# An encoder block on eight cores: attention output by residues, the softmax inverses at another place, gate units ahead of the last of them, and work moved between VectorE, ScalarE and GpSimd

## The chip, the cores and the metric

The kernel runs on one Trainium2 chip, on all 8 cores; each core computes one of the 8 sequences of the batch, and the cores exchange nothing. The metric is the device time in microseconds of the slowest core.

## The reference, cut to what matters

```python
h = rmsnorm(x, norm1_w)                       # x: (8, 2048, 1024)
q, k, v, conv_in, gate_logits = split(h @ w_in)
q = partial_rope(rmsnorm(q), cos, sin); k = partial_rope(rmsnorm(k), cos, sin)   # 3 groups x 8 heads x 64
for g, (window, dilation) in enumerate(((128, 1), (512, 4), (2048, 16))):
    outs[g], lses[g] = dilated_window_attention(q[:, :, g], k[:, :, g], v[:, :, g], dilation, 64)
attn = sum(softmax(lses) * outs)              # = sum of exp(s) v over the groups / sum of exp(s)
y_a = attn @ w_o_attn
u = a * sigmoid(b)                            # a, b = split(conv_in), 512 channels
u = silu(layernorm(depthwise_conv(u, width 31)))
y_b = u @ w_pw_conv
x = x + (sigmoid(gate_a) * y_a + sigmoid(gate_b) * y_b) @ w_out
x = x + (silu(gt) * up) @ w_ffn_out           # gt, up = split(rmsnorm(x) @ w_ffn_in), 2816 wide
```

A position attends to positions of its own residue modulo the dilation. In group 2 (dilation 16) a tile of 128 positions holds exactly one residue.

## The kernel before, in words

Everything is written out by hand: each of the five engines has one program (`sync`, `tensor`, `scalar`, `vector`, `gpsimd`), its order is the order of the code, and semaphores (`wait_ge`) tie them together. Weights arrive as float32 and are cast to bf16 by the loads, which GpSimd's queue issues; SyncE's queue issues the loads of x, the copies that turn the convolution's data, and the stores.

Stages, in order of time. (1) The first rms norm and the projection of the convolution's input, for four blocks `b` of 512 positions; `w_u` comes in four loads `uw0` to `uw3`, x in `x0a`, `x0`, `x1`, `x2`, `x3`. (2) Attention: a list `ENT` of NE = 50 entries (group, tile): 17 of group 0, 17 of group 1, 16 of group 2; 48 of them have keys (`HASK`, counted by `KI`). All engines run a software pipeline over `n`. In iteration `n` TensorE projects k of entry n, computes the scores of m = n-2 (half 1, then half 0), projects v of n-1 and q of n+1, transposes q of n and k of n-1 into one PSUM bank (`tbank`), and multiplies the weights by v (`weigh`, L337) for m, half 1 and then half 0. ScalarE squares q and k for their norms, takes the root (`rms`: L616, L618), copies v (L657) and takes the exp of the scores (`expo`, L628) of both halves. VectorE evacuates the transposes (L864 for q, L869 for k), sums the squares, scales q and k, masks, and adds the weighed values up in `acc` (`add_up`). GpSimd rotates (`rope`, L1073 to L1076) and masks one half in groups 0 and 1.

For an entry of group 2 the sum goes to one of three buffers `fb` instead; half the columns of each hold the sum of the exponentials. ScalarE turns it into its inverse by two Ln and one Exp (L674, L675, L677; called an inverse below) in the single buffer `rd`, and GpSimd multiplies by it twice (L1124, L1126), 64 partitions and 512 elements each, and stores into `attn4`, at the columns of residue t, that is at a stride of 16. `at_fin` counts these products. ScalarE's next inverse waits for them.

(3) 64 gate units: unit v = 4i + tb is 8 matmuls of gate chunk i for position block tb (L347), and a sigmoid on ScalarE (L702) into `gt`. The first four run at the pipeline's end. Their banks are v % 4, so a unit waits for the sigmoid of the fourth before it. Between them TensorE runs the convolution by Toeplitz matrices that VectorE builds (`toeplitz`, L893), in four quarters c0 to c3 in the order that `GORDER` sets; VectorE adds the bias (L898), ScalarE squares, GpSimd casts (L1142), TensorE sums. Then the layer norm: per quarter `cc`, four VectorE operations on 128 x 2048 float32 (`ln_rows`, L930 to L935; all operands in SBUF), a sigmoid on ScalarE (`ln_sig`, L689, placed behind the gate units 31, 36, 42 and 48), and a product (`ln_mult`, L940, counted by `ln_u`). SyncE turns each quarter with 16 copies (L247, `ucT`). The loads of `woa` and `wpw` go out when `ln_u` is 4.

(4) `merge`: per 128 output channels and block, 4 matmuls on the attention (L488) and 4 on the convolution (L494), two gate products on VectorE (L962, L964), a sum on GpSimd (L1171). `project_out`: 8 matmuls (L519), residual on VectorE (L981), square on ScalarE (L720), and a matmul that sums the squares (`n2_sum`, L505), one unit behind. (5) The feed-forward, L547, L550 and L566.

## Time and profile before

| | us |
|---|---|
| the two runs shown: median; lowest; highest | 1328.01; 1263.36; 1392.66 |
| the profiled execution | 1263.84 |
| its spans, cores 0 to 7 | 1253.0 to 1262.3 |
| granted TensorE clock, mean per core | 0.981 to 0.986 |
| busy on the slowest core: TensorE, VectorE, ScalarE, GpSimd | 1143.6, 625.5, 426.8, 386.1 |

The profile is that of core 3, the slowest of its execution. Its times are microseconds from the start of the span. Busy TensorE means matmuls in flight. What an engine's idle time costs is seen only from who waits for it; the chain of what ended last follows that back from the end.

### The profile page before, as it was taken

The numbers are of one execution on the slowest core, as the hardware profiler recorded it, in microseconds if no ns is written. First come the engines' busy times: TensorE is split into PE (matmuls) and PEld (weight loads), VectorE is DVE, ScalarE is ACT, GpSimd is POOL, SyncE is SP. The second block draws the span as 40 slices with busy tenths as digits, with TensorE's granted clock in tenths as the row PEclk, the third lists the DMA queues.
The fourth block names the chain that finished last, engine by engine and source line by source line (L and its number), as shares of the span: only waits on it lengthen the run. The fifth ranks groups of instructions, "written<-read, shape, count | busy, mean of one in ns | idle before, by whom it ended". The sixth has DMA issues, their size and how long they took to land.

```text
span 1262.3 us, 19882 instructions; the slowest of 8 cores (1253.0 to 1262.3 us)
## 1 busy us (share of the span) xinstructions
PE 1143.6 (91%) x6352; PEld 553.7 (44%) x6352; DVE 625.5 (50%) x886; ACT 426.8 (34%) x757; POOL 386.1 (31%) x499
## 2 busy tenths in 40 slices
PE   4999999999987766499978998899999999999998
PEld 1344554555554444255433443344444444444443
DVE  5445677777875555545916565422133112331135
ACT  4545655565555554445430222211100111001100
POOL 1005766666647777632005332000000010000000
PEclk9999999999999999799998999999999999999999
DMA  7943302300200000321455227632210233000015
GB/s 181 217 70 51 62 14 43 61 2 1 36 8 1 1 2 1 49 32 25 73 98 104 68 68 156 119 68 51 50 25 1 51 57 61 17 1 1 1 67 200
DMA packets 39539, 69.16 MB, mean 55 GB/s; under 512 B 19984, under 2 KB 20624, under 8 KB 37136
## 3 DMA queue, kind: packets, MB, share of 16 engines
q0 software_dynamic: 11808, 38.34, 18.8%
q1 hardware_dynamic: 27632, 29.56, 8.3%
q8 instruction: 55, 0.90, 0.3%
q14 instruction: 44, 0.36, 0.1%
HBM read 93.64 MB, written 8.39 MB: 81 GB/s over the span
## 4 chain that ended last, share of the span: by engine, by line
PE 71%; POOL 8%; DMA 5%; DVE 5%; ACT 4%; issue 4%; SPq 2%; ACTq 0%; DVEq 0%; POOLq 0%
PE ps_all L302 13%; PE ps_all L547 12%; PE ps_all L566 12%; PE ps_all L550 12%; DMA arena<-xb 4%; PE ps_all L347 3%; POOL arena L1126 3%; POOL arena L1124 3%; PE ps_all L519 3%; PE ps_all L337 2%; SPq L247 2%; PE ps_all L494 2%; PE ps_all L488 2%; PE ps_all L290 2%; DMA arena<-w_u 2%
## 5 line engine op out<-in xcount | busy, mean ns | idle before, releaser
L302 PE MATMUL ps_all<-arena 128*128 128x512 bf16 x1112 | 269.3, 387 | 2.6 <-DVE arena L851 2.6
L1006 DVE TENSOR_TENSOR arena<-ps_all,arena 128x512 bf16<-128x512 f32 x88 | 60.8, 691 | 238.0 <-PE ps_all L550 237.3
L731 ACT ACTIVATE arena<-ps_all 128x512 f32<-128x512 f32 x88 | 52.5, 597 | 357.8 <-PE ps_all L547 357.8
L302 PEld LDWEIGHTS ps_all<-arena 128*128 128x128 bf16 x1112 | 122.9, 120 | 102.5 <-issue 18.2
L547 PE MATMUL ps_all<-arena 128*128 128x512 bf16 x704 | 167.6, 381 | 0.0
L550 PE MATMUL ps_all<-arena 128*128 128x512 bf16 x704 | 166.3, 379 | 0.0
L566 PE MATMUL ps_all<-arena 128*128 128x512 bf16 x704 | 152.4, 379 | 0.0
L347 PE MATMUL ps_all<-arena 128*128 128x512 bf16 x480 | 106.1, 384 | 11.7 <-ACT arena L702 11.7
L851 DVE TENSOR_TENSOR arena<-ps_all,arena 128x512 bf16<-128x512 f32 x98 | 67.7, 691 | 87.5 <-ACT arena L618 87.5
L1028 DVE TENSOR_TENSOR arena<-ps_all,arena 128x512 f32<-128x512 f32 x96 | 66.4, 691 | 85.7 <-PE ps_all L566 85.7
L547 PEld LDWEIGHTS ps_all<-arena 128*128 128x128 bf16 x704 | 69.2, 98 | 84.0 <-issue 1.9
L566 PEld LDWEIGHTS ps_all<-arena 128*128 128x128 bf16 x704 | 68.9, 98 | 83.1
L550 PEld LDWEIGHTS ps_all<-arena 128*128 128x128 bf16 x704 | 68.9, 98 | 83.1
L1176 POOL DMA_DIRECT2D arena<-w_fi x22 | 11.7, 533 | 296.3 <-PE ps_all L550 264.4
L1073 POOL TENSOR_TENSOR arena<-arena 128x128 f32<-128x128 bf16 x98 | 49.8, 508 | 119.3 <-DVE arena L851 116.1
L628 ACT ACTIVATE arena<-ps_all 128x1024 bf16<-128x1024 f32 (+1 forms) x96 | 84.1, 876 | 1.5 <-PE ps_all L318 1.3
L337 PE MATMUL ps_all<-arena 128*128 128x128 bf16 x640 | 48.7, 219 | 33.6 <-DVE arena L1037 29.4
L347 PEld LDWEIGHTS ps_all<-arena 128*128 128x128 bf16 x480 | 47.2, 99 | 69.9 <-issue 15.1
L1037 POOL TENSOR_TENSOR arena<-arena,cm_sb 128x1024 bf16<-128x1024 bf16 x32 | 68.0, 2124 | 0.0
L1037 DVE TENSOR_TENSOR arena<-arena,cm_sb 128x1024 bf16<-128x1024 bf16 (+1 forms) x64 | 48.6, 759 | 37.5 <-ACT arena L628 37.5
L844 DVE TENSOR_REDUCE arena<-arena 128x8 f32<-128x512 bf16 x98 | 66.3, 676 | 1.7 <-ACT arena L666 1.2
L616 ACT ACTIVATE arena<-arena,cf_sb 128x8 f32<-128x8 f32 x98 | 29.3, 299 | 101.6 <-DVE arena L844 101.2
(138 smaller groups left out, 1410.6 us busy)
## 6 DMA issues: line engine op xcount, KB each, us to landing
arena<-w_fi POOLq DMA_DIRECT2D x22, 512.0 KB, 5.2
arena<-w_a POOLq DMA_DIRECT2D x9, 1024.0 KB, 12.5
arena<-xb SPq DMA_DIRECT2D x32, 256.0 KB, 3.7
outT<-arena SPq DMA_DIRECT2D x32, 256.0 KB, 2.2
arena<-xb SPq DMA_DIRECT2D x3, 2048.0 KB, 14.4
arena<-w_fo POOLq DMA_DIRECT2D x22, 256.0 KB, 6.0
arena<-arena SPq DMA_DIRECT2D x128, 32.0 KB
arena<-w_g POOLq DMA_DIRECT2D x15, 256.0 KB, 4.2
```

The source lines that it names most:

```text
L302: mm = e.matmul(psb[bank], lhsT=hT[:, kc, toks], rhs=w[:, kc, :], start=(kc == 0), stop=(kc == 7))
L337: mm = e.matmul(psb[6 + half][:, h4 * 128:h4 * 128 + 128], lhsT=vt[i % 3][:, v0:v0 + 128], rhs=pv[:, hh, prr, c0:c0 + 128], start=(pi == 0 ...
L347: mm = e.matmul(psb[v % 4], lhsT=gw_of[i][:, kc, :], rhs=hT[:, kc, tok(tb)], start=(kc == 0), stop=(kc == 7))
L547: mm = e.matmul(psb[2 * (nf % 2)], lhsT=fiw[f % 6][:, 0, kc, :], rhs=h2[tb][:, kc, :], start=(kc == 0), stop=(kc == 7))
L550: mm = e.matmul(psb[2 * (nf % 2) + 1], lhsT=fiw[f % 6][:, 1, kc, :], rhs=h2[tb][:, kc, :], start=(kc == 0), stop=(kc == 7))
L566: mm = e.matmul(psb[4 + nd % 4], lhsT=fo[:, c * 128:(c + 1) * 128], rhs=aT[tb][:, fi, :], start=(fi == 0), stop=(fi == len(grp) - 1))
L628: e.activation(out=pv[:, :, :, 0:nq], in_=st[:, :, :, 0:nq], func=AF.Exp, scale=0.125).then_inc(sem("at_exp"), 1)
L844: e.tensor_reduce(out=ss[i % 2], in_=sq.rearrange("p (h c) -> p h c", h=8), axis=AX.X, op=ALU.add).then_inc(sem(rdsem), 1)
L851: e.tensor_tensor(out=out[i % 2].rearrange("p (h c) -> p h c", h=8), in0=psb[bank].rearrange("p (h c) -> p h c", h=8), in1=rb, op=ALU.mult ...
L1006: e.tensor_tensor(out=aT[tb][:, fi, :], in0=psb[2 * (nf % 2) + 1], in1=sgf[nf % 2], op=ALU.mult).then_inc(sem("ffn_a"), 1)
L1028: e.tensor_tensor(out=x1[tb][:, c, :], in0=psb[4 + nd % 4], in1=x1[tb][:, c, :], op=ALU.add).then_inc(sem("ffn_acc"), 1)
L1037: return e.tensor_tensor(out=pv, in0=pv, in1=mb, op=ALU.mult)
```

## The change

The attention output is stored by residues: `attn4` gets 128 contiguous columns per tile of group 2 (`cols = slice(128 * t, 128 * t + 128)`), and the merge reads it in runs of 32 (`attnP`), as it reads the convolution's half. `fb`'s three buffers are permuted. ScalarE's inverse of entry f moves from the end of iteration f+3 to iteration f+4, between the rms of k and the copy of v; the last two stand behind the first eight sigmoids, and the gate units 4 and 5 get banks of their own; the sigmoids 3 and 8 wait for `at_fin`. Gate units keep their chunks' order but units 0 to 7 take blocks 0, 2, 1, 3. One chunk of gates stands between c1 and c2 in place of two. ScalarE copies k's transposes in VectorE's place. The Toeplitz matrices wait for `acc` and not for `at_fin`. GpSimd normalizes the last quarter, with two gate loads between its four operations. The sums of squares run two units behind. The first w_u load waits for half of x0, the second for the first, and a Square loads ScalarE's table at the start.

```diff
-    GORDER = ["g0", "g1", "c0", "c1", "g2", "c2", "c3", "g3", "g4", "g5", "g6", "g7"]
+    GORDER = [0, 1, 2, 3, -1, -2, 4, -3, -4] + list(range(5, 16))
+    GSEQ = [(0, 0), (0, 2), (0, 1), (0, 3), (1, 0), (1, 2), (1, 1), (1, 3)] + [(i, tb) for i in range(2, 16) for tb in range(NT)]
+    GBANK = [0, 1, 2, 3, 4, 5] + [(k - 6) % 4 for k in range(6, 64)]
...
-        def gate(v):
-            i, tb = v // 4, v % 4
-            if v >= 4:
-                e.wait_ge(sem("g_sig"), v - 3)
+        def gate(k):
+            i, tb = GSEQ[k]
+            if k == 4:
+                e.wait_ge(sem("at_exp"), 2 * NK)
+            if k >= 6:
+                e.wait_ge(sem("g_sig"), k - 3 if k >= 10 else k - 5)
...
-                    mm = e.matmul(psb[p0], lhsT=woa[:, c, kc, :], rhs=attn4[:, kc, tb * TB:(tb + 1) * TB], start=(kc == 0), stop=(kc == 3))
+                    mm = e.matmul(psb[p0], lhsT=woa[:, c, kc, :], rhs=attnP[:, kc, :, 32 * tb:32 * tb + 32], start=(kc == 0), stop=(kc == 3))
...
-                if c >= 1:
-                    n2_sum(tb, c - 1)
+                if c >= 2:
+                    n2_sum(tb, c - 2)
+            n2_sum(tb, 6)
             n2_sum(tb, 7)
...
-        for n in range(-1, NE + 3):
+        for n in range(-1, NE + 2):
             m = n - 2
             am = 0 <= m < NE and HASK[m]
+            if 0 <= n - 2 < NE and HASK[n - 2]:
+
+                i = KI[n - 2]
+                e.wait_ge(sem("t_k"), i + 1)
+                e.wait_ge(sem("ev_q"), min(n, NE))
+                e.activation(out=kT[i % 2], in_=tbank[:, 512:1024].rearrange("p (a t) -> p a t", a=4), func=AF.Copy).then_inc(sem("ev_k"), 1)
...
                 rms(n, KI[n], "ln_k", "red_k", "sc_k", ss_k, rs_k)
+            if 0 <= n - 4 < NE and ENT[n - 4][0] == 2:
+                inverse(n - 4)
...
+        for k in range(8):
+            gate(k)
+        inverse(NE - 2)
+        inverse(NE - 1)
...
-        e.wait_ge(sem("at_fin"), 32)
+        e.wait_ge(sem("acc_a"), NE)
+        e.wait_ge(sem("acc_b"), NE)
         toeplitz(0)
...
-        ln_rows(3)
         ln_mult(2)
...
         for cc in range(4):
+            if cc == 0:
+                e.wait_ge(sem("x0a"), 16)
             if cc == 1:
-                e.wait_ge(sem("x0a"), 16)
+                e.wait_ge(sem("uw0"), 16)
```

The instructions as they stand in a row: first ScalarE in one step of group 2. Before (L674 to L677 the inverse, L616 and L618 an rms, of q and then of k, L640 and L666 the squares, L628 the exp, L657 the copy of v):

```order
L666 ACTIVATE arena<-ps_all 128x512 [waits s_q_mm,s_red_q]
L674 ACTIVATE arena<-arena 64x512 [waits s_acc_a,s_acc_b,s_at_fin]
L675 ACTIVATE arena<-arena 64x512
L677 ACTIVATE arena<-arena 128x512 [waits s_fin_ln]
L616 ACTIVATE arena<-arena,cf_sb 128x8 [waits s_red_q,s_sc_q]
L618 ACTIVATE arena<-arena 128x8 [waits s_ln_q]
L640 ACTIVATE arena<-ps_all 128x512 [waits s_k_mm,s_red_k]
L628 ACTIVATE arena<-ps_all 128x512 [waits s_at_st,s_at_b]
L616 ACTIVATE arena<-arena,cf_sb 128x8 [waits s_red_k,s_sc_k]
L618 ACTIVATE arena<-arena 128x8 [waits s_ln_k]
L657 ACTIVATE arena<-ps_all 128x4x2x64 [waits s_v_mm,s_at_b,s_at_a]
L628 ACTIVATE arena<-ps_all 128x512 [waits s_at_st,s_at_a]
```

After, from the copy of k's transposes (L659) to the exp of half 0 (L638; L646 to L649 is the inverse, L686 the copy of v):

```order
L659 ACTIVATE arena<-ps_all 128x512 [waits s_t_k,s_ev_q]
L626 ACTIVATE arena<-arena,cf_sb 128x8 [waits s_red_q,s_sc_q]
L628 ACTIVATE arena<-arena 128x8 [waits s_ln_q]
L667 ACTIVATE arena<-ps_all 128x512 [waits s_k_mm,s_red_k]
L638 ACTIVATE arena<-ps_all 128x512 [waits s_at_st,s_at_b]
L626 ACTIVATE arena<-arena,cf_sb 128x8 [waits s_red_k,s_sc_k]
L628 ACTIVATE arena<-arena 128x8 [waits s_ln_k]
L646 ACTIVATE arena<-arena 64x512 [waits s_acc_a,s_acc_b,s_at_fin]
L647 ACTIVATE arena<-arena 64x512
L649 ACTIVATE arena<-arena 128x512 [waits s_fin_ln]
L686 ACTIVATE arena<-ps_all 128x4x2x64 [waits s_v_mm,s_at_b,s_at_a]
L638 ACTIVATE arena<-ps_all 128x512 [waits s_at_st,s_at_a]
```

The inverse has moved from behind the square of q to between the rms of k and the copy of v; the exp of half 0 is now behind it.

GpSimd, from the last casts of the convolution to the loads for the merge. Before:

```order
L1083 DMA arena<-w_g 128x1024 [waits s_g_mm] x2
L1142 CAST arena<-arena 128x512 [waits s_cv_y,s_ln_mm] x8
L1083 DMA arena<-w_g 128x1024 [waits s_g_mm] x6
L1156 DMA arena<-w_oa 128x4096 [waits s_ln_u]
L1157 DMA arena<-w_pw 128x4096
```

After:

```order
L1171 CAST arena<-arena 128x512 [waits s_cv_y,s_ln_mm] x8
L1191 TENSOR_TENSOR arena<-arena 128x2048 [waits s_ln_var,s_cv_ysq,s_cv_yb]
L1194 TENSOR_TENSOR arena<-arena 128x2048 [waits s_lp,s_ln_rs]
L1110 DMA arena<-w_g 128x1024 [waits s_g_mm]
L1197 TENSOR_TENSOR arena<-arena,vecs_sb 128x2048 [waits s_lp]
L1110 DMA arena<-w_g 128x1024 [waits s_g_mm]
L1200 TENSOR_TENSOR arena<-arena,vecs_sb 128x2048 [waits s_lp]
L1110 DMA arena<-w_g 128x1024 [waits s_g_mm] x5
L1205 DMA arena<-w_oa 128x4096 [waits s_ln_u]
```

Four operations of the norm stand between the casts and the gate loads of chunks 9 to 15.

## Rows read from the trace of the kernel before

**Rows 1.** Stages: length, busy of PE, PEld, DVE, ACT, POOL, clock, DMA, GB/s.

```profile
97.00:341.00 244.00, 239.15 (x1824) 126.55 (x1824) 177.59 (x286) 145.27 (x286) 161.17 (x233) 0.99 0.20 31
358.00:503.00 145.00, 106.84 (x709) 64.57 (x708) 88.33 (x144) 73.67 (x165) 99.43 (x111) 0.98 0.00 1
...
803.00:1262.00 459.00, 456.02 (x2110) 206.44 (x2108) 132.52 (x192) 54.32 (x90) 15.87 (x30) 1.00 0.21 47
```

**Rows 2.** TensorE in order of time: start, length, line, [idle before, releaser].

```profile
366.73 0.38 PE L337 MATMUL ps_all<-arena 128*128 128x128 bf16 x4 [0.89 <-DVE arena L1037]
...
375.04 0.38 PE L337 MATMUL ps_all<-arena 128*128 128x128 bf16 x4 [1.32 <-DVE arena L1037]
```

**Rows 3.** ScalarE in order of time, two steps with an inverse.

```profile
427.49 0.63 ACT L674 ACTIVATE arena<-arena 64x512 f32<-64x512 f32 x1 [2.37 <-POOL arena L1126]
...
438.00 0.63 ACT L674 ACTIVATE arena<-arena 64x512 f32<-64x512 f32 x1 [2.38 <-POOL arena L1126]
...
439.92 0.28 ACT L616 ACTIVATE arena<-arena,cf_sb 128x8 f32<-128x8 f32 x1
```

**Rows 4.** Costliest groups: xcount | busy us, mean ns | idle before.

```profile
L1171 POOL TENSOR_TENSOR arena<-arena 128x512 bf16<-128x512 f32 x32 | 40.6, 1269 | 52.5 <-DVE arena L964 52.5
...
L1124 POOL TENSOR_TENSOR arena<-arena 64x512 bf16<-64x512 f32 x16 | 37.9, 2368 | 7.0 <-ACT arena L677 5.2
...
L869 DVE COPY arena<-ps_all 128x512 bf16<-128x512 bf16 x48 | 19.8, 412 | 0.0
```

**Rows 5.** Order of time, around 435, 500 and 559 us.

```profile
435.24 0.42 DVE L1037 TENSOR_TENSOR arena<-arena,cm_sb 128x512 bf16<-128x512 bf16 x1 [0.31 <-ACT arena L628]
...
494.37 0.43 POOL L1073 TENSOR_TENSOR arena<-arena 128x128 f32<-128x128 bf16 x1 [1.99 <-DVE arena L851]
...
502.68 0.63 ACT L677 ACTIVATE arena<-arena 128x512 f32<-128x512 f32 x1
...
503.52 2.38 POOL L1124 TENSOR_TENSOR arena<-arena 64x512 bf16<-64x512 f32 x1 [0.62 <-ACT arena L677]
...
503.90 1.79 DVE L1037 TENSOR_TENSOR arena<-arena,cm_sb 128x512 bf16<-128x512 bf16 x1 [3.27 <-ACT arena L628]
...
559.02 3.35 DVE L893 TENSOR_TENSOR arena<-arena,cm_sb 128x6144 bf16<-128x6144 bf16 x1
...
559.30 3.54 POOL L1142 CAST arena<-arena 128x512 bf16<-128x512 f32 x1 [0.50 <-DVE arena L898]
...
562.29 3.77 DVE L893 TENSOR_TENSOR arena<-wx_sb,cm_sb 128x6144 bf16<-128x6144 bf16 x1
```

**Rows 6.** TensorE in order of time, end of the attention.

```profile
499.21 0.38 PE L337 MATMUL ps_all<-arena 128*128 128x128 bf16 x4 [1.87 <-DVE arena L1037]
...
527.49 8.70 PE L347 MATMUL ps_all<-arena 128*128 128x512 bf16 x31 [10.72 <-ACT arena L702]
...
550.06 1.52 PE L456 MATMUL ps_all<-arena 128*128 128x128 bf16 x24
```

**Rows 7.** Chain that ended last, start: start, length, what.

```profile
1.61 11.40 DMA arena<-w_u
...
13.09 14.43 DMA arena<-xb
```

**Rows 8.** Order of time, gate units, norm and first merge.

```profile
583.74 50.24 PE L347 MATMUL ps_all<-arena 128*128 128x512 bf16 x232
...
586.35 2.29 DVE L930 TENSOR_TENSOR arena<-arena 128x2048 f32<-128x2048 f32 x1
...
666.40 1.86 PE L494 MATMUL ps_all<-arena 128*128 128x512 bf16 x4 [10.14 <-DMA arena<-arena]
```

**Rows 9.** Chain that ended last, before the merge (SPq: a DMA issue).

```profile
632.29 0.61 SPq L247
...
641.47 9.90 SPq L247
...
663.67 2.60 DMA arena<-arena
```

More of the change, by code:

```diff
@@ L429, in tensor, with gates @@
                 weigh(m, 0)
-        def gates(c):
-            for i in (2 * c, 2 * c + 1):
-                if i > 0:
-                    e.wait_ge(sem(gw_sem[i][0]), gw_sem[i][1])
-                    for tb in range(NT):
-                        gate(4 * i + tb)
+        def gates(i):
+            if i > 0:
+                e.wait_ge(sem(gw_sem[i][0]), gw_sem[i][1])
+                for k in range(4 * i, 4 * i + 4):
+                    gate(k)
         def cv_sums(q):
@@ L465, in tensor @@
         for step in GORDER:
-            if step == "c0":
+            if step == -1:
                 e.wait_ge(sem("ug"), 64 * 16)
@@ L469, in tensor @@
                 e.wait_ge(sem("acc_b"), NE)
-                e.wait_ge(sem("at_exp"), 2 * NK)
-            if step[0] == "g":
-                gates(int(step[1]))
+                e.wait_ge(sem("g_sig"), 6)
+            if step >= 0:
+                gates(step)
             else:
-                conv(int(step[1]))
+                conv(-step - 1)
         def merge(tb):
@@ L591, in root @@
             e.activation(out=rs1[b % 2], in_=rs1[b % 2], func=AF.Exp, scale=-0.5).then_inc(sem("n1_rstd"), 1)
+        e.wait_ge(sem("cf"), 1)
+        e.activation(out=cf[:, 4:5], in_=cf[:, 0:1], func=AF.Square).then_inc(sem("warm"), 1)
         squares(0)
@@ L689, in ln_sig, with gate @@
             e.activation(out=sgc, in_=y[:, 16 * cc:16 * cc + 16, :], func=AF.Sigmoid).then_inc(sem("ln_s"), 1)
+        def gate(k):
+            i, tb = GSEQ[k]
+            e.wait_ge(sem("g_mm"), k + 1)
+            if k == 3:
+                e.wait_ge(sem("at_fin"), 28)
+            if k == 8:
+                e.wait_ge(sem("at_fin"), 32)
+            e.activation(out=gt[tb][:, i, :], in_=psb[GBANK[k]], func=AF.Sigmoid, bias=vecs[:, V_BG + i:V_BG + i + 1],
+                         scale=1.0).then_inc(sem("g_sig"), 1)
+        for k in range(8):
+            gate(k)
+        inverse(NE - 2)
+        inverse(NE - 1)
         for step in GORDER:
-            c = int(step[1])
-            if step[0] == "c":
-                for q in range(4 * c, 4 * c + 4):
+            if step < 0:
+                for q in range(4 * (-step - 1), 4 * -step):
                     cv_square(q)
                 continue
-            for v in range(8 * c, 8 * c + 8):
-                i, tb = v // 4, v % 4
-                e.wait_ge(sem("g_mm"), v + 1)
-                if v == 3:
-                    e.wait_ge(sem("at_fin"), 32)
-                e.activation(out=gt[tb][:, i, :], in_=psb[v % 4], func=AF.Sigmoid, bias=vecs[:, V_BG + i:V_BG + i + 1],
-                             scale=1.0).then_inc(sem("g_sig"), 1)
-                if v == 25:
+            for k in range(4 * step, 4 * step + 4):
+                if k >= 8:
+                    gate(k)
+                if k == 21:
                     e.wait_ge(sem("ln_var"), 1)
@@ L1147, in gpsimd, with over_g, over_m @@
             cv_copy(q)
-        for i in (8, 9):
-            load_g(i)
+        load_g(8)
         for q in range(8, 16):
             cv_copy(q)
-        for i in range(10, 16):
+        yc = y[:, 48:64, :]
+        def over_g(v):
+            return v.rearrange("p (o m) -> p o m", o=1).broadcast_to([128, 16, 128])
+        def over_m(v0):
+            return vecs[:, v0 + 48:v0 + 64].rearrange("p (g o) -> p g o", o=1).broadcast_to([128, 16, 128])
+        e.wait_ge(sem("ln_var"), 1)
+        e.wait_ge(sem("cv_ysq"), 16)
+        e.wait_ge(sem("cv_yb"), 16)
+        e.tensor_tensor(out=yc, in0=yc, in1=over_g(mean), op=ALU.subtract).then_inc(sem("lp"), 1)
+        e.wait_ge(sem("lp"), 1)
+        e.wait_ge(sem("ln_rs"), 1)
+        e.tensor_tensor(out=yc, in0=yc, in1=over_g(rstd), op=ALU.mult).then_inc(sem("lp"), 1)
+        load_g(9)
+        e.wait_ge(sem("lp"), 2)
+        e.tensor_tensor(out=yc, in0=yc, in1=over_m(V_LW), op=ALU.mult).then_inc(sem("lp"), 1)
+        load_g(10)
+        e.wait_ge(sem("lp"), 3)
+        e.tensor_tensor(out=yc, in0=yc, in1=over_m(V_LB), op=ALU.add).then_inc(sem("ln_y3"), 1)
+        for i in range(11, 16):
             load_g(i)
```

55 lines of the change are left out of this document (27 added, 28 removed).

## Prediction

> **What bounds the kernel now.** I read, in this order, the page's chain of what ended last, the busy time by stage, the order of time of single steps, and the costliest groups. The chain is mostly TensorE. Between 97 and 341 us, groups 0 and 1 of the attention, TensorE is busy 239.15 of 244 us, and from 803 us on (feed-forward) 456.02 of 459 [rows 1]: what other engines gain there is worth nothing. The change can pay in four places only: group 2 of the attention (358 to 503 us, TensorE busy 106.84 of 145), its end (503 to 528 us), the wait ahead of the merge, and the DMA-bound start.
>
> A group-2 step without an inverse lasts 8.31 us, from the weighing of half 0 (L337) to the next one [rows 2]; one with an inverse lasts 10.51 us, from inverse to inverse, and in it ScalarE stands 2.38 us before L674, waiting for GpSimd's second product with the previous inverse (L1126) [rows 3]. So the loop of the long steps is: inverse, rms of q, scaling on VectorE, rope on GpSimd, two products with the inverse (2.37 us the first [rows 4], the second a little more), next inverse.
>
> **Output by residues (contiguous columns).** The two GpSimd products write 512 elements at a stride of 16. The nearest row is the merge's sum L1171, 1.27 us for 512 elements of the same types, stored contiguously, against 2.37 [rows 4]. Bounds 1.27 and 2.37; I take 1.3, as types and count are equal. The loop above shrinks by more than 2.2 us and would fall to 8.3, the length of the bare step. The merge pays nothing: TensorE already reads the convolution's half in runs of 32, and VectorE's product with it already has the permuted view of PSUM.
>
> **Inverses later.** Before, the inverse stood at the end of ScalarE's iteration, where nothing that TensorE awaits is behind it: 1.92 us (438.00 to 439.92) in the shadow of VectorE [rows 3]. After, it stands between the rms of k and the copy of v, and behind it is the exp of half 0, then the mask, then the last weighing (L337), and behind that, in TensorE's order, the next projection, scores and exp. TensorE already waits 1.32 us at L337 without any inverse [rows 2], so this is the loop of the 8.31 us step and the 1.92 us are added in full: 10.2 us. The GpSimd chain is no longer late: its products start 0.84 us after the last of the three activations (502.68 to 503.52, [rows 5]) and end some 6 us before the next inverse. Behind ScalarE's wait for the accumulators nothing new is queued up: they are ready an iteration before. Twelve in-loop inverses: the first step costs 1.9 more than before (its inverse was hidden), eleven gain 10.51 - 10.2 = 0.36: **-2.1 us**.
>
> **k's transposes on ScalarE.** 48 copies of 0.41 us leave VectorE (L869) [rows 4] and take about 0.6 on ScalarE, as its other operations of 512 elements do (L677, 0.63 [rows 5]). In groups 0 and 1 TensorE covers this; in group 2 the copy waits for the k transposes and the q evacuation, and behind it stands the rms of q, which is not on the loop above: between the last weighing and the next k square TensorE's projection (8 x 0.22 = 1.73 us) covers it. Nothing; if that cover were gone, the 0.2 us by which it is longer than VectorE's, in each of 14 steps.
>
> **End of the attention.** Before, the first sigmoid stands behind the last inverse, and TensorE waits 10.72 us for it and then runs slowly [rows 6]. Working from the weighing of the last full step (499.21 before [rows 6], 497.1 after: T): iteration NE has gate unit 1 (some 1.8), scores (0.3), exp and inverse on ScalarE (2.5), copy of v, then gate unit 2, which waits for that copy (to T+7.4), transposes, the k copy, gate unit 3 (8.5 to 10.3), scores, exp, inverse, exp, mask, last weighing to T+15.0. Gate units 4 to 7 then run at once (spare banks 4, 5) to T+22.0; ScalarE's sigmoids end at 22.8; a table load (1.28), then twice an inverse with its products (1.9 + 0.3 + 2.7 = 4.9): T+33.9, sigmoid 8 to 34.7. TensorE fills with units 8 to 11 to 28.9 and waits 5.8. Units 12 to 15 (1.73 each) end at T+41.7 = 538.8, where the convolution starts; before, it starts at 550.06 [rows 6]. With the 2.1 from above that is **-11.2**; I give 1 us back for a slow clock after the wait of 5.8.
>
> **Start.** Before, the first half of x and the first w_u load run side by side (11.40 us), then x1 with the second w_u (14.43 us), and the next loads after them [rows 7]. After the change w_u 0 waits for the first half of x and w_u 1 for w_u 0; behind both on GpSimd's queue stand all the loads that follow. The bytes up to the landing of x1 are the same and the DMA share is full, but x1 is issued only when everything ahead of it has landed, so a gap of one latency opens. Bounds -1 and +3, I take **+1.2**. The table warmed early saves 1.28 us ahead of a root that then waits for the loads anyway.
>
> **A quarter of the layer norm on GpSimd.** This decides the case. VectorE sheds four operations of 2.29 us [rows 8], GpSimd gets four on 2048 elements: by L1171 [rows 4] and the small L1073 (0.43 us for 128 [rows 5]) 2.2 ns an element, 4.6 us each; by L1124 9.3. Do they overlap with VectorE's? No row has f32 against f32. The nearest: a mask of 0.42 us took 1.79 and ended with the GpSimd product that was running, and a GpSimd cast of 512 elements took 3.54, until a VectorE product of two SBUF operands ended; it then got in ahead of the next one, already queued [rows 5]. Bounds: full overlap and strict turns; I take turns, since both rows are of VectorE operations with two SBUF inputs, as the layer norm's are. The Trainium skill (SBUF — State Buffer, "Who interferes with whom") says that a VectorE instruction with two SBUF inputs contends with a GpSimd one that reads SBUF, and whoever issues first holds the shared port pair for its whole length. That speaks against this part of the change; the sum by it is the 1262 below, and 1245 if it did not hold for these operations. By that rule, the bf16 rows agree.
>
> Let G be the start of the gate units behind the convolution (583.74 before); VectorE's first norm operation starts at G+2.6 (586.35) [rows 8]. In turns VectorE ends its first four operations at G+25.6 (before, at about G+13.7), GpSimd its four at 30.2. VectorE's next chunk ends at 39.7, the products with the sigmoid at 41.9, 53.5, 57.9 and 62.3. ScalarE's first sigmoid of the norm stands behind gate unit 27 and waits until 25.6; TensorE, four banks ahead, has done unit 31 at 20.7 and waits 7.6 us; at the second it waits 7.5, at the third 1.3. Its gate units end at G + 44 x 1.73 + 16.4 = G+92.4, not G+76. The copies that turn the output (SyncE, 0.65 us each) go on without a break from the second product: 48 x 0.65 = 31.2, the stall under the woa and wpw loads, before 9.90 in one issue and 10.6 in all, and 2.6 of landing [rows 9]: G+98.0. Four gate units move behind the convolution (6.9 us), so G = 583.74 - 6.9 - 11.2 + 1.0 + 1.2 = 567.8, the gates end at 660 and the copies at **665.8, against 666.40 before** [rows 8]. Everything won before is spent here; without the turns it would be near 650.
>
> **Merge and after.** The wait ahead of the first conv product shrinks from 10.14 us to about 4: -0.5 for the clock. The sums of squares one step later spare part of a microsecond at the start and the end of each project_out, not where x slices are late and the square comes late with them: -1, an estimate with no more behind it than that.
>
> **Sum.** Own time of the profiled execution 1263.84 (span 1262.3, and 1.5 around it). At the merge -0.6, clock -0.5, sums -1: **1262 us**. The shown median, 1328, lies between two runs, 1263.36 and 1392.66; my number is for executions like the first.
>
> **Rivals.**
> 1. GpSimd and VectorE overlap on f32 in the norm. VectorE ends at G+45.4, copies: the second product at 36.9 + 31.2 + 10.6 + 2.6 = G+81.3 = 649.1, gates G+77. Merge 16.7 earlier: 1245. Against it the two rows of [rows 5].
> 2. The inverse hides (the step stays 8.3 us): 12 x 1.9 = 23 us earlier, and with turns as above all of it lasts: 1240. Against it the 1.32 us wait at L337.
> 3. Slower: GpSimd's f32 rate with 2-D operands is that of L1124 whatever the store. The step's product then holds the mask up by 0.85 us (11.0 a step, 10.4 us more in all), the last two inverses cost 4.5 more, and the norm's four operations 37 instead of 18.4 us: 1262 + 10.4 + 4.5 + 18.6 = 1295. It decides from a first product (L1156) above some 1.5 us: from there it reaches the mask.
> 4. The start gap is 3 us and the stall of the copies longer under the same loads: 1268.
>
> **Chances.** Forecast 0.60 (1254 to 1271), rival 1 0.17, rival 2 0.08, rival 3 0.08, rival 4 0.07. The range takes in rivals 1, 2 and 4 and leaves out rival 3 and the combination of 1 with 2: 1239 to 1276. By more than 2% (25 us, about what a measurement of this kernel can tell from none) faster: 0.07, slower 0.07, within 0.86.
>
> **What would show it.** The products with the inverse at 1.3 us; group-2 steps at 10.2 us with ScalarE no longer waiting for GpSimd; convolution start near 540; the norm's VectorE operations at about 7 us while GpSimd's run, and TensorE waiting twice for 7 us in the gate units; last copy landing near 666. Steps of 8.3 us, or norm operations still at 2.3 us beside GpSimd's, would prove me wrong.

## Result, and the profile after

| | kernel before | changed kernel |
|---|---|---|
| device time, median | 1265.24 us (lowest 1263.36) | 1274.19 us (lowest 1270.37) |
| spans of the eight cores, profiled execution | 1253.0 to 1262.3 | 1253.6 to 1275.0 |
| ratio, after to before | | 1.0066, 95% interval 1.0054 to 1.0079 |

The changed kernel is 0.66% slower. Some executions were slower by up to 14%, the cores of one die or both at a lower clock; the two medians above take them in, and every ratio and every other time below leaves them out (without them the medians are 1264.65 and 1272.4 us).

The slowest core is no longer the same kind of core: before, the eight lie in two close groups, now two of them still end at 1253.6 and one ends 21 us later. So the stages are compared core by core, as mean and extremes over the eight (read from TensorE's order of time on each core; "gates" are the 44 gate units behind the convolution, before 40).

| stage, us | before | after |
|---|---|---|
| start to first weighing | 112.5 (110.8 to 113.5) | 112.5 (108.1 to 116.7) |
| first to last weighing | 402.8 (402.5 to 403.1) | 407.5 (400.5 to 418.2) |
| last weighing to the gates | 67.6 | 58.7 |
| gates to the merge's first product | 71.5 | 92.0 |
| that to the output projection | 38.0 | 28.7 |
| output projection to TensorE's last product | 561.9 | 560.6 |

The sum moves by +5.7 us in the mean and more on the slowest core, and the second row is where the cores part.

**Group 2 of the attention.** The stretch 376 to 480 us of core 1 (first line) and core 6 (second): length, busy time of PE, PEld, DVE, ACT and POOL, granted clock, DMA.

```profile
376.00:480.00 104.00, 79.93 (x432) 41.63 (x430) 52.66 (x80) 52.92 (x114) 42.21 (x68) 0.80 0.00 1
...
376.00:480.00 104.00, 70.89 (x478) 43.71 (x476) 59.39 (x90) 60.20 (x130) 52.26 (x80) 0.98 0.00 1
```

Core 1 is busier with fewer products (432 against 478): its clock is 0.80. Core 6 has 0.98. TensorE in order of time, core 6:

```profile
443.80 0.38 PE L342 MATMUL ps_all<-arena 128*128 128x128 bf16 x4 [3.22 <-DVE arena L1062]
444.02 1.90 PE L307 MATMUL ps_all<-arena 128*128 128x512 bf16 x8
...
453.98 0.38 PE L342 MATMUL ps_all<-arena 128*128 128x128 bf16 x4 [3.19 <-DVE arena L1062]
```

and core 1:

```profile
446.30 0.59 PE L342 MATMUL ps_all<-arena 128*128 128x128 bf16 x4 [3.36 <-DVE arena L1062]
446.68 3.62 PE L307 MATMUL ps_all<-arena 128*128 128x512 bf16 x8
...
450.56 2.60 PE L307 MATMUL ps_all<-arena 128*128 128x512 bf16 x8
...
458.40 0.38 PE L342 MATMUL ps_all<-arena 128*128 128x128 bf16 x4 [2.47 <-DVE arena L1062]
```

Both wait for the mask: 3.2 us on core 6, 2.5 to 3.4 on core 1. Before, it was 1.32 us in a step without an inverse [rows 2] and 1.87 in one with it [rows 6]. On core 6 the projection behind it takes 1.90 us and the step 10.18. On core 1 the same eight products take 3.62, twice as long (1.2 GHz in place of 2.4), and the step is 12.1 us. Steps of 11.4 to 12.2 us fill group 2 on cores 0 and 1 and most of it on core 4; cores 2, 3, 5 and 7 have three each, core 6 one, and their others are 10.2 to 11.0.

ScalarE on core 6 shows what makes the wait:

```profile
439.18 0.30 ACT L626 ACTIVATE arena<-arena,cf_sb 128x8 f32<-128x8 f32 x1 [2.23 <-DVE arena L871]
...
439.81 0.63 ACT L646 ACTIVATE arena<-arena 64x512 f32<-64x512 f32 x1
440.46 0.63 ACT L647 ACTIVATE arena<-arena 64x512 f32<-64x512 f32 x1
441.18 0.63 ACT L649 ACTIVATE arena<-arena 128x512 f32<-128x512 f32 x1
441.71 0.58 ACT L686 ACTIVATE arena<-ps_all 128x512 bf16<-128x512 f32 x1
442.19 0.59 ACT L638 ACTIVATE arena<-ps_all 128x512 bf16<-128x512 f32 x1
```

The inverse (L646 to L649) lies between the rms of k and the exp of half 0 (L638) that the mask needs; the products with it are quick and no longer awaited, 1.26 us against 2.37 in [rows 4]:

```profile
442.01 1.26 POOL L1156 TENSOR_TENSOR arena<-arena 64x512 bf16<-64x512 f32 x1 [4.21 <-ACT arena L649]
```

**End of the attention**, TensorE on core 3:

```profile
517.43 0.53 PE L342 MATMUL ps_all<-arena 128*128 128x128 bf16 x4 [2.76 <-DVE arena L1062]
517.75 15.56 PE L354 MATMUL ps_all<-arena 128*128 128x512 bf16 x64
540.53 9.18 PE L354 MATMUL ps_all<-arena 128*128 128x512 bf16 x32 [7.22 <-ACT arena L716]
549.55 1.52 PE L462 MATMUL ps_all<-arena 128*128 128x128 bf16 x24
```

and ScalarE there, the table loads around the last two inverses:

```profile
527.21 1.28 ACT L646 ACT_TABLE_LOAD   x1
...
538.41 1.28 ACT L716 ACT_TABLE_LOAD   x1 [2.94 <-POOL arena L1158]
```

It answers to [rows 6]: the wait is 7.22 in place of 10.72 us with four gate units more done, and the 32 products behind it take 9.18 us.

**The norm** on core 1, VectorE:

```profile
595.52 2.29 DVE L954 TENSOR_TENSOR arena<-arena 128x2048 f32<-128x2048 f32 x1
599.83 4.50 DVE L957 TENSOR_TENSOR arena<-arena 128x2048 f32<-128x2048 f32 x1 [2.02 <-ACT arena L735]
604.43 6.41 DVE L958 TENSOR_TENSOR arena<-arena,vecs_sb 128x2048 f32<-128x2048 f32 x1
610.95 5.52 DVE L959 TENSOR_TENSOR arena<-arena,vecs_sb 128x2048 f32<-128x2048 f32 x1
616.39 5.70 DVE L954 TENSOR_TENSOR arena<-arena 128x2048 f32<-128x2048 f32 x1
622.19 2.29 DVE L957 TENSOR_TENSOR arena<-arena 128x2048 f32<-128x2048 f32 x1
```

GpSimd:

```profile
595.88 6.30 POOL L1191 TENSOR_TENSOR arena<-arena 128x2048 f32<-128x2048 f32 x1 [3.53 <-DVE arena L941]
602.38 6.32 POOL L1194 TENSOR_TENSOR arena<-arena 128x2048 f32<-128x2048 f32 x1 [0.20 <-POOL arena L1191]
...
609.26 5.05 POOL L1197 TENSOR_TENSOR arena<-arena,vecs_sb 128x2048 f32<-128x2048 f32 x1
...
614.88 5.05 POOL L1200 TENSOR_TENSOR arena<-arena,vecs_sb 128x2048 f32<-128x2048 f32 x1
```

and TensorE's gate units and first merge products:

```profile
592.93 20.88 PE L354 MATMUL ps_all<-arena 128*128 128x512 bf16 x96
619.19 10.48 PE L354 MATMUL ps_all<-arena 128*128 128x512 bf16 x40 [5.38 <-ACT arena L716]
634.20 31.14 PE L354 MATMUL ps_all<-arena 128*128 128x512 bf16 x131 [4.53 <-ACT arena L716]
...
684.83 1.02 PE L494 MATMUL ps_all<-arena 128*128 128x512 bf16 x4 [1.14 <-ACT arena L716]
685.69 1.03 PE L500 MATMUL ps_all<-arena 128*128 128x512 bf16 x4
```

GpSimd's operations end at 602.18, 608.70, 614.31 and 619.93, and VectorE's 2.15 us behind each: 604.33, 610.84, 616.47, 622.09. A VectorE operation (2.29 alone) waits until GpSimd's is done and then runs in full. TensorE waits twice, and the products behind each wait are slow for a while: 40 take 10.48 us where full clock gives 8.7. (The third gate row shows them up to 665 us; they end at 683.7.) On core 1 the merge's product with the turned output (L500) waits for nothing, on the others for at most 1.9 us, where it waited 10.14 us in [rows 8].

### The profile page after: what moved, and what is told of

It reads as the page before. It is cut to its first block, busy times and chain, and to the rows that moved or that the text cites. A ratio compares the mean times of both kernels' runs of the same rounds, so it can differ in the third digit from the quotient of the medians.

```text
span 1275.0 us, 19941 instructions; the slowest of 8 cores (1253.6 to 1275.0 us)
## 1 busy us (share of the span) xinstructions
PE 1168.3 (92%) x6352; PEld 558.0 (44%) x6352; DVE 613.8 (48%) x834; ACT 459.9 (36%) x808; POOL 368.8 (29%) x503
## 4 chain that ended last, share of the span: by engine, by line
PE 78%; DVE 5%; ACT 5%; issue 5%; DMA 4%; POOL 1%; ACTq 0%; DVEq 0%; SPq 0%; POOLq 0%
PE ps_all L307 16%; PE ps_all L554 12%; PE ps_all L573 12%; PE ps_all L557 12%; PE ps_all L354 7%; PE ps_all L525 3%; PE ps_all L342 3%; DMA arena<-xb 2%; PE ps_all L295 2%; PE ps_all L494 2%; PE ps_all L500 2%; PE ps_all L298 2%; ACT arena L638 2%; DMA arena<-w_u 1%; PE ps_all L327 1%
## 5 line engine op out<-in xcount | busy, mean ns | idle before, releaser
L307 PE MATMUL ps_all<-arena 128*128 128x512 bf16 x1112 | 287.2, 406 | 2.6 <-DVE arena L878 2.6
L557 PE MATMUL ps_all<-arena 128*128 128x512 bf16 x704 | 166.3, 379 | 0.0
L554 PE MATMUL ps_all<-arena 128*128 128x512 bf16 x704 | 166.3, 379 | 0.0
L573 PE MATMUL ps_all<-arena 128*128 128x512 bf16 x704 | 152.4, 379 | 0.0
L354 PE MATMUL ps_all<-arena 128*128 128x512 bf16 x480 | 112.1, 398 | 17.2 <-ACT arena L716 17.2
L878 DVE TENSOR_TENSOR arena<-ps_all,arena 128x512 bf16<-128x512 f32 x98 | 67.8, 691 | 56.6 <-ACT arena L628 56.4
L638 ACT ACTIVATE arena<-ps_all 128x1024 bf16<-128x1024 f32 (+1 forms) x96 | 84.2, 878 | 5.7 <-PE ps_all L323 5.4
L354 PEld LDWEIGHTS ps_all<-arena 128*128 128x128 bf16 x480 | 48.6, 102 | 79.9 <-issue 28.5
L1100 POOL TENSOR_TENSOR arena<-arena 128x128 f32<-128x128 bf16 x98 | 45.6, 466 | 92.4 <-DVE arena L878 89.2
L525 PE MATMUL ps_all<-arena 128*128 128x512 bf16 x256 | 60.7, 386 | 3.9 <-DVE arena L1006 3.9
```

The source lines that it names most:

```text
L307: mm = e.matmul(psb[bank], lhsT=hT[:, kc, toks], rhs=w[:, kc, :], start=(kc == 0), stop=(kc == 7))
L354: mm = e.matmul(psb[GBANK[k]], lhsT=gw_of[i][:, kc, :], rhs=hT[:, kc, tok(tb)], start=(kc == 0), stop=(kc == 7))
L525: mm = e.matmul(psb[4 + u % 2], lhsT=wo[:, c, kc, :], rhs=z[tb % 2][:, kc, :], start=(kc == 0), stop=(kc == 7))
L554: mm = e.matmul(psb[2 * (nf % 2)], lhsT=fiw[f % 6][:, 0, kc, :], rhs=h2[tb][:, kc, :], start=(kc == 0), stop=(kc == 7))
L557: mm = e.matmul(psb[2 * (nf % 2) + 1], lhsT=fiw[f % 6][:, 1, kc, :], rhs=h2[tb][:, kc, :], start=(kc == 0), stop=(kc == 7))
L573: mm = e.matmul(psb[4 + nd % 4], lhsT=fo[:, c * 128:(c + 1) * 128], rhs=aT[tb][:, fi, :], start=(fi == 0), stop=(fi == len(grp) - 1))
```

## Experiments

Twelve kernels, each timed beside the kernel before. Stage figures are means over the cores of the profiled execution, read as in the table above. A fill is a row of products whose result is overwritten: it keeps TensorE busy and changes nothing else. Where an expectation speaks of 1274 us for the changed kernel, it means the median of the result, 1274.2. The ratios of 10 and 11 have wide intervals because one run of the kernel before beside them took 1280.2 us; without it both ratios would be 0.002 higher.

| | time, us | ratio to before (95%) | first to last weighing | gates to merge |
|---|---|---|---|---|
| changed kernel | 1272.4 | 1.0066 (1.0054, 1.0079) | 407.5 | 92.0 |
| 1 norm back on VectorE | 1258.9 | 0.9956 (0.9941, 0.9970) | 404.1 | 78.7 |
| 2 inverse ahead of rms of k | 1246.9 | 0.9871 (0.9855, 0.9886) | 381.6 | 90.9 |
| 3 both | 1234.0 | 0.9766 (0.9751, 0.9781) | 381.5 | 78.7 |
| 4 fill in the step | 1263.0 | 0.9992 (0.9979, 1.0005) | 397.0 | 92.0 |
| 5 = 3 + old start | 1237.0 | 0.9780 (0.9762, 0.9798) | 381.6 | 78.7 |
| 6 before + columns alone | 1231.8 | 0.9744 (0.9723, 0.9765) | 373.2 | 71.5 |
| 7 = 3 + k copies on VectorE | 1234.3 | 0.9767 (0.9750, 0.9785) | 383.1 | 78.8 |
| 8 = 3 + fill at the end | 1232.9 | 0.9754 (0.9738, 0.9769) | 381.7 | 78.7 |
| 9 = 1 + inverse at its old place | 1229.4, 1230.5 | none, two runs | 377.6 | 78.7 |
| 10 = 9 + fill at the end | 1226.6 | 0.9685 (0.9617, 0.9753) | 377.6 | 78.7 |
| 11 = 10 + old start | 1229.3 | 0.9696 (0.9615, 0.9777) | 377.5 | 78.7 |
| 12 = 10 + k copies on VectorE | 1224.8 | 0.9686 (0.9667, 0.9705) | 373.1 | 78.8 |

**1. Norm back on VectorE.** In POOL's program the four operations go, in VectorE's:

```diff
         ln_mult(1)
+        ln_rows(3)
         ln_mult(2)
...
-                if k in (27, 32, 38, 41):
+                if k in (27, 32, 38, 44):
```

> The changed kernel with the last quarter of the layer norm back on VectorE (chunk 3 between the products of chunks 1 and 2, its sigmoid behind gate unit 44); nothing else altered. Theory (GpSimd and VectorE take strict turns in the norm, and that costs TensorE about 15 us of waiting in the 44 gate units behind the convolution): the norm's VectorE operations all take 2.3 us; the gate units, 90.8 us long in the changed kernel, take 76 to 77; the wait for the turned output ahead of the first product with it comes back (some 6 to 8 us, because the copies need 82.7 us from the start of these units, as in the kernel before), so some 10 to 11 us of the time come off: 1263 us. Rival (the stretch is bound by something else, the sigmoids or the copies): the gate units stay at 88 to 91 us and the time at 1274. The loss of clock in group 2 of the attention is not touched by either.

Measured 1258.9 us, 13.5 less. The gates take 77.5 us on every core, and TensorE and VectorE show (core 0)

```profile
581.48 50.41 PE L354 MATMUL ps_all<-arena 128*128 128x512 bf16 x228
632.95 26.06 PE L354 MATMUL ps_all<-arena 128*128 128x512 bf16 x117 [1.07 <-ACT arena L716]
```

```profile
597.76 2.29 DVE L957 TENSOR_TENSOR arena<-arena 128x2048 f32<-128x2048 f32 x1
```

The turns cost 13.3 us of stage, and the time follows. The clock in group 2 is lost as before, on other cores: core 1, worst in the changed kernel, needs 401.3 us from first to last weighing here, and core 0 411.3. The wait for the turned output did not come back as expected: it is 0.51 us at most (core 0), since the turned output is there 80.2 us after the gates' start, where I had 82.7, and the last gate unit ends at 77.5.

**2. Inverse one place ahead.**

```diff
+            if 0 <= n - 4 < NE and ENT[n - 4][0] == 2:
+                inverse(n - 4)
             if 0 <= n < NE and HASK[n]:
                 rms(n, KI[n], "ln_k", "red_k", "sc_k", ss_k, rs_k)
-            if 0 <= n - 4 < NE and ENT[n - 4][0] == 2:
-                inverse(n - 4)
```

> The changed kernel with the in-loop inverses moved by one place: ahead of the rms of k (after the exp of half 1) in place of behind it. ScalarE stands 2.2 us there, waiting for VectorE's sum of k, and an inverse needs 1.95. Theory (behind the rms of k the inverse is in series with the loop of exp, mask and weighing, and the wait of 3.2 us that it makes for TensorE costs some cores half their clock in the projection behind it): steps of group 2 of 8.3 to 8.5 us on all cores in place of 10.2 to 11.9, the wait ahead of the weighing below 1.5 us, granted clock over 376 to 480 us at 0.97 or more on every core, last weighing near 487 to 490 us, spread between the cores back to the 8 us of the kernel before; time near 1240. Rival 1 (the step is bound elsewhere, by GpSimd's products or the accumulators): steps stay near 10.2 us and only the clock may change: 1262 to 1274. Rival 2 (the clock is lost whatever the wait): some cores keep steps a microsecond or more longer than the others.

Measured 1246.9 us, 25.5 less than the changed kernel: of the parts undone singly, this one place cost most. Steps are 8.8 to 9.1 us on all eight cores, at a clock of 1.00. That is 0.65 more than with the columns alone (below); TensorE on core 3, then VectorE and GpSimd, say why:

```profile
437.43 0.38 PE L342 MATMUL ps_all<-arena 128*128 128x128 bf16 x4 [1.81 <-DVE arena L1062]
```

```profile
436.00 1.18 DVE L1062 TENSOR_TENSOR arena<-arena,cm_sb 128x512 bf16<-128x512 bf16 x1 [0.32 <-ACT arena L638]
```

```profile
435.63 1.26 POOL L1158 TENSOR_TENSOR arena<-arena 64x512 bf16<-64x512 f32 x1
```

The mask takes 1.18 us, against 0.42 in [rows 5], and ends 0.3 us behind GpSimd's second product. The inverse itself is hidden; what it sends to GpSimd now falls on the mask.

**3. Both.** Edits 1 and 2 together.

> Both edits together: in-loop inverses ahead of the rms of k, last quarter of the norm on VectorE. If the two costs are separate, the gains add up: 24 us (slowest core more) and 10 to 11 us, so about 1228 us, and faster than the kernel before by 2.9%. Rival (with the attention 24 us shorter the convolution or the copies of the turned output wait for a load that was hidden, wo, wpw or the turned u): only part of it lasts, 1235 to 1245, and a wait for a DMA stands at the start of the convolution or ahead of the merge.

Measured 1234.0, 38.4 less than the changed kernel where the two alone gave 13.5 and 25.5: the costs are separate. The norm's part is 12.9 us here, where no core loses its clock. I had put 1228, with steps of 8.3 to 8.5 us.

**4. More work, less time.** `psb[6]` is the bank that the weighing of half 0 fills next.

```diff
-                e.wait_ge(sem("mask_a"), KI[m + 1])
                 if m >= 1:
                     e.wait_ge(sem("acc_a"), m)
+                if ENT[m][0] == 2 and n < NE:
+                    for kc in range(8):
+                        e.matmul(psb[6], lhsT=ident, rhs=hT[:, kc, 0:512], start=True, stop=True)
+                e.wait_ge(sem("mask_a"), KI[m + 1])
                 weigh(m, 0)
```

> The changed kernel with work added and nothing taken away: in each group-2 step TensorE computes 8 products of 512 columns whose result is overwritten (into the bank that the weighing of half 0 is about to fill) while it would wait for the mask; the output is unchanged. At full clock they take 1.73 us of a wait of 3.2. Theory (the wait of 2.5 to 3.4 us in each step is what costs cores 0, 1 and 4 half the clock in the next projection): no core falls to half clock in group 2, all steps are 10.2 us, last weighing between 510 and 518 us on every core, slowest core 1262 to 1265, time about 1264, 0.8% less than the changed kernel although it does more. Rival (the low clock comes of something else, of load or of the die): cores with steps of 11.4 to 11.9 us remain, and the time stays at 1274 or rises.

Measured 1263.0 us against 1272.4 with 8 products more per step; the intervals of the two ratios (0.9992 and 1.0066) lie apart. Core 1 in the same stretch, and a step of it (L437 is the fill):

```profile
376.00:480.00 104.00, 89.37 (x574) 52.21 (x573) 60.88 (x92) 61.46 (x134) 51.76 (x81) 1.00 0.01 1
```

```profile
443.65 1.89 PE L437 MATMUL ps_all<-arena,cm_sb 128*128 128x512 bf16 x8
446.92 0.38 PE L342 MATMUL ps_all<-arena 128*128 128x128 bf16 x4 [1.38 <-DVE arena L1065]
447.14 1.90 PE L307 MATMUL ps_all<-arena 128*128 128x512 bf16 x8
```

The mask comes as late as before the fill, but the projection behind it takes 1.90 on every core, steps are 10.1 us (the first 10.4, one 10.6), and first to last weighing is 396.7 to 397.1 us on all eight. So the slow steps were the idle wait's doing, and a step of 10.1 to 10.2 us is what the inverse's place makes by itself. With 400.5 us the best core of the changed kernel had still lost 3.5.

**5. Old start** (on kernel 3).

```diff
-            if cc == 0:
-                e.wait_ge(sem("x0a"), 16)
             if cc == 1:
-                e.wait_ge(sem("uw0"), 16)
+                e.wait_ge(sem("x0a"), 16)
```

> The kernel with both edits (inverses ahead of the rms of k, norm on VectorE) and also the old start: w_u 0 waits for nothing, w_u 1 for the first half of x. Theory (the new waits at the start cost the slower cores about 3 us: the first weighing comes at 108 to 117 us on the eight cores, in the kernel before at 111 to 113.5): first weighing back at 111 to 114 on all cores, time 2 to 3 us below that of the kernel with both edits (1234.0): 1231.5. Rival (the spread of the start has another cause, or evens out later): first weighing still spread over 7 to 8 us, time 1234.

The first weighing is back at 111.2 to 112.7 us (109.1 to 116.1 in kernel 3), but the time is 1237.0, not lower: the intervals of the two ratios overlap. All start together, but cores 1, 3, 5 and 7 are 1.2 us behind 0, 2 and 4 at the merge's start, 9.6 at the end of the output projection and 11.1 at the end. The start is worth nothing that can be measured; why cores that start together come apart later was not tried.

**6. Columns alone** (on the kernel before): the output stored by residues, the merge reading it so, and nothing else of the change.

```diff
-                cols = slice(t, t + 16 * 127 + 1, 16)
+                cols = slice(128 * t, 128 * t + 128)
...
```

> The kernel before with one part of the change alone: the attention output stored by residues (contiguous columns), and the merge reading it permuted; inverse at its old place at the end of the iteration. Theory (the long steps of 10.51 us were bound by GpSimd's products, and the old place of the inverse costs TensorE nothing): products 1.25 to 1.3 us, steps with an inverse 8.3 to 8.6 us, last weighing near 493 us in place of 515, time 1241, faster than before by 1.8%. Rival (the inverse holds up something at its old place too once GpSimd is quick): steps 9 to 10 us, time 1250 to 1258.

Measured 1231.8: 2.6% faster than before, from one part of the change. I had expected 1241, since I took 8.3 to 8.6 us for the long steps and no gain outside them. They are 8.15 us, TensorE and ScalarE of core 3:

```profile
431.35 0.38 PE L338 MATMUL ps_all<-arena 128*128 128x128 bf16 x4 [1.18 <-DVE arena L1040]
...
439.51 0.38 PE L338 MATMUL ps_all<-arena 128*128 128x128 bf16 x4 [1.18 <-DVE arena L1040]
```

```profile
429.89 0.59 ACT L629 ACTIVATE arena<-ps_all 128x512 bf16<-128x512 f32 x1
430.37 0.60 ACT L667 ACTIVATE arena<-ps_all 128x512 bf16<-128x512 f32 x1
431.00 0.63 ACT L675 ACTIVATE arena<-arena 64x512 f32<-64x512 f32 x1
...
432.91 0.29 ACT L617 ACTIVATE arena<-arena,cf_sb 128x8 f32<-128x8 f32 x1
```

Here the inverse (L675) stands behind the exp that the mask needs (L629) and TensorE's wait is 1.18 us. First to last weighing falls by 29.6 us on every core alike, and 2.3 more come at the end of the attention.

**7. k's copies back on VectorE** (on kernel 3): the copy of `tbank[:, 512:1024]` leaves ScalarE's iteration and stands behind VectorE's evacuation of q, as before the change.

> The kernel with both edits, with k's transposes copied by VectorE again. Theory (the move of these copies is worth nothing either way; in group 2 it was covered by the projection): time within 2 us of 1234.0, steps of group 2 the same within 0.1 us. Rival (each is on the path in group 2, 0.2 us shorter on VectorE or in the way of its mask): 14 steps by 0.2 to 0.4 us, 3 to 6 us either way.

Measured 1234.3 against 1234.0, steps of 8.8 us in both: nothing, with the inverse ahead of the rms of k. (Cores 1 and 7 have one slow step each, 10.2 and 10.5 us.)

**8. Fill at the end of the attention** (on kernel 3).

```diff
+            if k == 12:
+                e.wait_ge(sem("acc_a"), NE)
+                for j in range(24):
+                    e.matmul(psb[6], lhsT=ident, rhs=hT[:, j % 8, 0:512], start=True, stop=True)
```

> The kernel with both edits and 24 products of 512 columns more (5.2 us at full clock, result overwritten), which TensorE computes in its wait of 7.2 us for the sigmoid ahead of gate unit 12. Theory (after that wait the next 32 products take 9.0 to 9.2 us in place of 6.9 because the clock was lowered in it): with the fill they take 7.0, convolution start 2 us earlier, time near 1232. Rival (the slow stretch is not the wait's doing): 9 us again, time 1234.

TensorE on core 2, fill (L354) and the gate products behind the wait:

```profile
514.82 5.34 PE L354 MATMUL ps_all<-arena,cm_sb 128*128 128x512 bf16 x24
522.22 7.07 PE L358 MATMUL ps_all<-arena 128*128 128x512 bf16 x31 [2.05 <-ACT arena L720]
```

7.07 us on seven cores, in place of 9.0 to 9.7 in kernel 3: a second place where a wait had taken the clock. On core 4 they still take 8.75 us, behind the same fill and the same remaining wait of 2.05. Last weighing to gates falls from 60.0 to 57.8 us; of the time 1.1 us, with overlapping intervals.

**9. Inverse at its old place** (on kernel 1).

```diff
-            if 0 <= n - 4 < NE and ENT[n - 4][0] == 2:
-                inverse(n - 4)
...
+            if 0 <= n - 3 < NE - 2 and ENT[n - 3][0] == 2:
+                inverse(n - 3)
```

> The changed kernel with the in-loop inverses at their old place (end of ScalarE's iteration, one iteration earlier) and the last quarter of the norm on VectorE; the last two inverses stay behind the sigmoids. It differs from the first experiment (norm back alone, 1258.9 us) in the place of twelve inverses only. Theory (at the old place an inverse costs TensorE nothing, ahead of the rms of k it still costs 0.65 us of a step): steps of 8.1 to 8.3 us, as with the columns alone, last weighing 7 to 8 us earlier than with the inverses ahead of the rms of k, time about 1226.5. Rival (k's copy, now on ScalarE behind the inverse, becomes late for the scores): steps of 8.8 us or more, 1234 or more.

Measured 1229.4 and 1230.5 us. Steps are 8.65 us, between theory and rival, and TensorE on core 3 names the rival's wait:

```profile
427.87 0.29 PE L323 MATMUL ps_all<-arena 64*128 64x128 bf16 x4 [0.29 <-ACT arena L659]
```

The scores wait for k's copy, which stands behind the inverse on ScalarE.

**10 and 11. With the fill at the end, and with the old start too.**

> As the one with the old place, and 24 overwritten products more in TensorE's wait ahead of gate unit 12. Theory: start of the gate units behind the convolution 2.4 us earlier, as the fill gave with the inverses ahead of the rms of k (60.1 to 57.7 us from the last weighing to there), time 1 to 2 us below the kernel without the fill: 1225. Rival: no difference.

> As the one with the old place and the fill, and the old start (w_u 0 waits for nothing). Theory from the run with the old start (first weighing at 111 to 113 us on all cores, but the cores 1, 3, 5, 7 lose 5 to 6 us more ahead of the output projection than 0, 2, 4): time equal to that with the new start within 3 us, odd cores slower than even ones by 8 to 11 us. Rival (the start is worth its 3 us for the slowest core): 1222.

1226.6 and 1229.3 us. The intervals are wide and overlap; the fill shows in the stage (57.8 to 56.4 us), by less than the 2.4 expected, the old start in the spread of the first weighing (109.7 to 112.7) and not in the time. Cores 1, 3, 5 and 7 end 5 us behind 0, 2 and 4 in kernel 11, not 8 to 11. In both kernels the 32 products behind the filled wait take 7.07 us on three cores only and 8.75 on five.

**12. Old place, fill, k's copies on VectorE.**

> As the one with the old place and the fill (1226.6 us), and k's transposes copied by VectorE again. With the old place the copy on ScalarE stands behind the inverse, ends 0.3 us too late for the scores, and the steps took 8.65 us. Theory (the two moves are worth nothing apart but cost 0.5 us a step together: with the copy on VectorE the steps are 8.15 us, as with the columns alone): 13 steps by 0.5 us, last weighing about 373 us behind the first in place of 377.5, time 1221. Rival (the wait for the copy hides one for the q evacuation or the sum behind it on VectorE, 0.4 us longer now): steps stay at 8.5 to 8.65 and the time at 1226.

Steps of 8.15 us (8.1 to 8.2), first to last weighing 373.1, as with the columns alone: the copy and the old place together cost the 0.5 us. The time is 1224.8, not 1221: of the 4.4 us won there, last weighing to gates takes 1.7 back (58.1 us against 56.4) and the stages at the start and the end about 1 each (113.6 and 562.2 us). The filled wait keeps the clock on one core only; core 0:

```profile
509.66 8.75 PE L358 MATMUL ps_all<-arena 128*128 128x512 bf16 x32 [2.04 <-ACT arena L714]
```

Its time is the lowest, 3.1% under the kernel before, but the intervals do not tell it from 10 and 11. The copy costs nothing in one order and 4.4 us of this stage in the other.

## Why the prediction was wrong

I forecast 1262 us, no change, with everything won in the attention spent again in the norm. The direction missed: it became 0.66% slower.

- **The failed step is "Inverses later".** It priced the place rightly in series, "10.2 us": 10.18 on core 6, 10.1 with the fill. But it took the longer wait of TensorE as the whole cost and put the clock in the loop at nothing. The wait grows from 1.9 us in the old steps with an inverse (1.3 in those without) to 3.2, and on seven cores that costs clock in three or more steps: steps of 11.4 to 12.2 us, 407.5 us in the mean and 418.2 us at worst from first to last weighing, where I had put 402.8 - 4.1 = 398.7 (2.1 for the loop, 2.0 for its end). Experiment 4 shows the cause, by filling the wait: 397.0 on every core. Its time, 1263.0, leaves 1.0 of the 10.4 us between the forecast and 1272.4. The sign stood in my own rows: after its wait of 10.72 us TensorE "runs slowly" [rows 6]. I gave it 1 us back there and nothing in the loop. The -2.1 us had a slip of its own: 10.51 less 8.31 + 1.92 is 0.28 and not 0.36, which makes it -1.2.
- **Rival 2 pointed at the lever.** An inverse that hides gives steps of 8.15 us; at its old place it does (experiment 6). The price of its new place was 397.0 - 377.6 = 19.4 us even at full clock (experiments 4 and 9), and 23.8 us together with k's copies on ScalarE (4 and 6); I had set against it only the old loop of 10.51 us, which the contiguous columns had already broken by themselves.
- **Output by residues** was right: 1.26 us a product. Its worth was read only through the place of the inverse, hence a few us in place of 29.6.
- **k's transposes on ScalarE**, "nothing", held with the inverse ahead of the rms of k (experiment 7); for the changed kernel itself it was not run. In the order with the inverse at its old place it is 0.5 us a step (9, 12).
- **End of the attention:** from the last weighing to the convolution 32.1 us measured on core 3, 26.7 forecast. The 64 products behind the last weighing took 15.56 us in place of 13.8 (64 x 0.216) after a wait of 2.76; the table load back to the sigmoid (L716, 1.28) was not in my sum; and the 32 products behind the wait of 7.22 took 9.18 where 6.9 is full clock. 1.7 + 1.3 + 2.3 is the difference; I had given 1 for clock in all.
- **Start:** +1.2 forecast; the mean is unmoved (112.5) and the slowest core 3 us later, which does not reach the time (experiments 5, 11).
- **The norm** (G is the start of the gate units behind the convolution) was right in its mechanism: strict turns, GpSimd 4.37 us with two full operands and 3.46 with a broadcast vector by the differences of the ends (4.6 forecast), first sigmoid at G + 23.6 (25.6). That the gates' 90.8 us lie so near to the 92.4 forecast is in part luck: TensorE waits 5.4 and 4.5 us, where I had 7.6, 7.5 and 1.3, and slower products behind the waits, for which I had no term, add 4.6. In [rows 5] the mask ended 0.2 us ahead of GpSimd's product, not with it as I read. By the Trainium skill (SBUF — State Buffer, "Who interferes with whom") the one that issues first holds the shared port pair for the instruction's length; the ends 2.15 us apart agree, now for f32 operands as well. Undone, it gives 13 us of stage (1, 3).
- **Merge:** I forecast a wait of about 4 us for the turned output; there is 1.9 at most. The product came at G + 92.8 on core 1, where it waits for nothing, and at G + 94.8 at the latest, not at G + 98.0: the copies were done earlier than I had them.
- **Sums of squares one step later:** output projection to TensorE's last product 1.2 us shorter in the mean, -1 forecast. No run isolates it: the kernels that have it lie between 560.4 and 562.2 us, the two that do not at 561.9 and 562.1.

Cores 2 and 6, where little clock was lost, ended at 1253.6 us against 1254.2 and 1254.3 before: there the forecast's balance holds, but by misses that cancel. Last weighing to gates came out at 58.7 us where the forecast's terms give 54.5 (26.7, 1.0 for the clock, and 26.8 for the convolution with four gate units fewer), and the merge's product 3 to 5 us earlier than forecast; core 6 also reached its first weighing 2.4 us earlier than before. It is the slowest core that the failed step decides.

## What to carry to other kernels

Price each part of a change against the kernel with the other parts done: here one part (contiguous stores) was worth 2.6%, and its neighbours, which the old profile let me price at about nothing together, took it all back. When an operation moves on an in-order engine, look at what TensorE awaits behind it: the old place, behind the exp that the mask needs, cost nothing, one place ahead of the rms of k 0.65 us a step, the new place 2 us. And when a change lengthens a wait of TensorE that returns each step, count not the wait alone but slower products behind it, on the slowest of the cores.
